# A fused two-block layer on one core: the latent-attention head pairs split into rounded high and low parts

## The edit

The queries and keys of a head pair are no longer copied once. For each of the two query tiles and the two key tiles ACT writes a rounded copy and DVE the difference between PSUM and that copy; the third query tile (the 64-wide parts of both heads) is copied by DVE. The turn of that tile and its rotation move from the start of the next iteration to the end of the own one, and the rotated part of each head is stacked on 128 partitions: rounded value in one half, difference in the other. The rotated key is kept as a rounded tile and a difference tile. A score block is five fp32r matmuls of 512 columns in place of two f32 ones. The diff, cut to its core:

```diff
-    uq = [Product(f"uq{j}", mw_uq, 1, 1, 3, 1, "copy1", half=1, width=384, pack="heads", col0=384 * j, dest=Q_SETS[j % 2], banks=4)
+    uq = [Product(f"uq{j}", mw_uq, 1, 1, 3, 1, "heads1", half=1, width=384, pack="heads", col0=384 * j, dest=Q_SETS[j % 2], banks=4)
           for j in range(8)]
-    ukv = [Product(f"ukv{j}", mw_ukv, 1, 1, 4, 2, "copy2", src="ps", col0=GW * j, dest=KV_SETS[j % 2], banks=4) for j in range(8)]
+    ukv = [Product(f"ukv{j}", mw_ukv, 1, 1, 4, 2, "keys2", src="ps", col0=GW * j, dest=KV_SETS[j % 2], banks=4) for j in range(8)]
...
+                elif p.kind == "heads1" and n < 2:
+                    wait_tile(act, p, i, n)
+                    nc.scalar.activation(BIGR[:, p.dest[n], :], PB[p.bank[i, n]][:, 0:T], ACT.Copy).then_inc(heads_high, 1)
+                elif p.kind == "keys2":
+                    wait_tile(act, p, i, n)
+                    if n % 2:
+                        nc.scalar.activation(dest_ap(p, i, n), PB[p.bank[i, n]][:, :], ACT.Copy).then_inc(act_freed, 1)
+                    else:
+                        nc.scalar.activation(rounded(p.dest[n]), PB[p.bank[i, n]][:, :], ACT.Copy).then_inc(heads_high, 1)
...
+                if p.kind == "heads1":
+                    j, bank = uq.index(p), PB[p.bank[i, n]][:, 0:T]
+                    if n < 2:
+                        dve.wait_ge(heads_high, 4 * j + n + 1)
+                        nc.vector.tensor_sub(q_low(j, n), bank, BIGR[:, p.dest[n], :].bitcast(F32)).then_inc(dve_freed, 1)
+                    else:
+                        wait_tile(dve, p, i, n)
+                        nc.vector.tensor_copy(d, bank).then_inc(dve_freed, 1)
+                if p.kind == "keys2":
+                    j, h = ukv.index(p), n // 2
+                    dve.wait_ge(heads_high, 4 * j + h + 3)
+                    if j:
+                        la_pe.wait(dve, "s", j - 1, 2 * h + 1)
+                    nc.vector.tensor_sub(k_low(h), halves(PB[p.bank[i, n]][:, :]), halves(rounded(p.dest[n]).bitcast(F32))).then_inc(dve_freed, 1)
...
-            la_dve.inc(v.tensor_copy(KZ[1][64:128, :], KZ[0][64:128, :]), "kz", 0)
-            la_dve.inc(v.memset(KZ[1][0:64, :], 0.0), "kz", 1)
-            la_dve.wait(dve, "kz", 0)
-            la_dve.inc(v.memset(KZ[0][64:128, :], 0.0), "kz", 2)
+            la_dve.inc(v.tensor_copy(KRH, KRT), "kh")
+            la_dve.wait(dve, "kh")
+            la_dve.inc(v.tensor_sub(KRL, KRT, KRH.bitcast(F32)), "kl")
 
...
-        KZ = [KRT, BIG[:, 74:76, :].rearrange("p a t -> p (a t)")]
+        KRH, KRL = rounded(74), rounded(76)
+        q_low = lambda j, h: XS[:, 12 + 2 * (j % 2), h, 0:T]
+        k_low = lambda h: XS[:, 15, :, 0:T] if h == 0 else BIGR[:, 47:65:17, :]
+        q_rope = lambda j, h: XS[:, 13, h, 0:T] if j < 7 else BIGR[:, 44 + h, :]
...
-                    la_dve.wait(pe, "r3", a)
+                    la_dve.wait(pe, "ql", a, 1)
                 else:
                     la_act.wait(pe, "v", a, 0)
-                pe.matmul(bank[:, :], tile(q_of(a)[h])[:, qt * P:(qt + 1) * P], k_of(a, h), start=True, stop=False)
-                la_pe.inc(pe.matmul(bank[:, :], tile(q_of(a)[2])[:, qt * P:(qt + 1) * P], KZ[h], start=False, stop=True),
-                          "s", a, u)
+                rows_ = slice(qt * P, (qt + 1) * P)
+                q_hi, q_lo, k_hi = BIGR[:, q_of(a)[h], rows_], q_low(a, h)[:, rows_], rounded(KV_SETS[a % 2][2 * h])
+                pe.matmul(bank[:, :], q_hi, k_hi, start=True, stop=False)
+                pe.matmul(halves(bank[:, :]), q_hi, k_low(h), start=False, stop=False)
+                pe.matmul(bank[:, :], q_lo, k_hi, start=False, stop=False)
+                pe.matmul(bank[:, :], q_rope(a, h)[:, rows_], KRH, start=False, stop=False)
+                la_pe.inc(pe.matmul(bank[:, :], q_rope(a, h)[:, rows_], KRL, start=False, stop=True), "s", a, u)
+
+            def turn_rope(j):
+                pe.wait_ge(dve_freed, uq[j].free0 + 3)
+                if j:
+                    la_act.wait(pe, "e", j - 1, 2)
+                la_pe.inc(pe.matmul(PB[5][:, 0:T], ROT, tile(q_of(j)[2]), start=True, stop=True), "rot", j)
 
...
-                    pe.wait_ge(act_freed, uq[a].free0 + 3)
-                    pe.wait_ge(act_freed, ukv[a].free0 + 4)
-                    if a:
-                        la_act.wait(pe, "e", a - 1, 2)
-                    la_pe.inc(pe.matmul(PB[5][:, 0:T], ROT, tile(q_of(a)[2]), start=True, stop=True), "rot", a)
+                    pe.wait_ge(dve_freed, ukv[a].free0 + 2)
+                    pe.wait_ge(act_freed, ukv[a].free_act0 + 2)
...
+                if products_on:
+                    turn_rope(j)
                 product(ukv, 3)
...
-                    act_evac(act, uq[j], 0, 2)
...
+            def rope(j):
+                x = tile(q_of(j)[2])
+                la_pe.wait(dve, "rot", j)
+                dve_rope(dve, x, PB[5][:, 0:T], ("r1", "r2", "r3"), (j,))
+                st.wait(dve, "r3", j)
+                own = [slice(64 * h, 64 * h + 64) for h in range(2)]
+                for h in range(2):
+                    st.inc(v.tensor_copy(q_rope(j, h)[own[h], :], x[own[h], :]), "qh", j, h)
+                st.wait(dve, "qh", j, 1)
+                for h in range(2):
+                    st.inc(v.tensor_sub(q_rope(j, h)[own[1 - h], :], x[own[h], :], q_rope(j, h)[own[h], :].bitcast(F32)),
+                           "ql", j, h)
+
...
-                if att:
-                    la_pe.wait(dve, "rot", a)
-                    dve_rope(dve, tile(q_of(a)[2]), ("r1", "r2", "r3"), (a,))
-                    if a % 2:
-                        dve_last_gates(dve, a // 2)
+                if att and a % 2:
+                    dve_last_gates(dve, a // 2)
                 if on:
                     dve_evac(dve, uq[j], 0, 0)
                     dve_evac(dve, uq[j], 0, 1)
@@ -3112,6 +3163,8 @@
                     dve_unit(dve, UNITS[ukv[0].name, 0, 0][0])
                     dve_unit(dve, UNITS[ukv[0].name, 0, 0][1])
                 if on:
+                    dve_evac(dve, ukv[j], 0, 0)
+                if on:
                     dve_unit(dve, UNITS[uq[j].name, 0, 0][0])
                 if att:
                     probs(a, 1)
@@ -3125,11 +3178,15 @@
                     probs(a, 2)
                     output(a, 1)
                     maxima(a, 3)
+                if on:
+                    dve_evac(dve, ukv[j], 0, 2)
                 if 0 < j < 8:
                     dve_unit(dve, UNITS[ukv[j].name, 0, 0][0])
                 if att:
                     probs(a, 3)
                     output(a, 2)
+                if on:
+                    rope(j)
                 if 0 < j < 8:
                     dve_unit(dve, UNITS[ukv[j].name, 0, 0][1])
```

More of the change, by code:

```diff
@@ L59, in plan @@
         p.chunk0, p.tile0 = chunk, tile
-        p.freed = "act" if p.kind in ("copy1", "copy2", "grp", "gain1", "gain2") else "dve"
-        p.free0 = count[p.freed]
+        by_act = {"copy1": range(4), "copy2": range(4), "grp": range(4), "gain1": range(4), "gain2": range(4), "keys2": (1, 3)}
+        p.freed = ["act" if n in by_act.get(p.kind, ()) else "dve" for n in range(p.tiles)]
+        p.free0, p.free_act0 = count[p.freed[0]], count["act"]
         chunk += p.chunks * p.groups
@@ L72, in plan @@
                     bank = 2 * (i % 2) + n // 2
-                    count[p.freed] += 1
+                    count[p.freed[n]] += 1
                     p.bank[i, n], p.bank_wait[i, n] = bank, None if n % 2 else last.get(bank)
                     if n % 2:
-                        last[bank] = (p.freed, count[p.freed])
+                        last[bank] = (p.freed[n], count[p.freed[n]])
                     continue
@@ L231, in build @@
         BIG = sb("big", [P, NB, T])
+        BIGR = nc.alloc_sbuf_tensor_at("big_rounded", [P, NB, T], F32R, offset=nc.sbuf_base - NB * T * 4)
         XS_AT = nc.sbuf_base
@@ L263, in build @@
         gate_ready, resid = sem("gate_ready"), sem("residual_step")
+        heads_high = sem("heads_high")
         ada_loaded = [sem("ada_loaded0"), sem("ada_loaded1")]
@@ L332, in packed, with rounded @@
             return [lambda buf, raw: buf[:, :, 0:p.width]]
+        def rounded(t):
+            return BIGR[:, t:t + 2, :].rearrange("p a t -> p (a t)")
         def act_high(act, p, i, j):
@@ L2780, in dve_latents @@
             la_pe.wait(dve, "kr")
-            dve_rope(dve, KRT[:, 0:T], ("kr1", "kr2", "kr3"), ())
+            dve_rope(dve, KRT[:, 0:T], PB[5][:, 0:T], ("kr1", "kr2", "kr3"), ())
             la_dve.wait(dve, "kr3")
-            la_dve.inc(v.tensor_copy(KZ[1][64:128, :], KZ[0][64:128, :]), "kz", 0)
-            la_dve.inc(v.memset(KZ[1][0:64, :], 0.0), "kz", 1)
-            la_dve.wait(dve, "kz", 0)
-            la_dve.inc(v.memset(KZ[0][64:128, :], 0.0), "kz", 2)
+            la_dve.inc(v.tensor_copy(KRH, KRT), "kh")
+            la_dve.wait(dve, "kh")
```

(29 more changed lines are left out.)

## What the kernel has to compute

```python
q = (rms_norm_2(c_q, q_norm) @ w_uq).reshape(B, L, MLA_HEADS, QK_NOPE_DIM + QK_ROPE_DIM)
q_nope, q_rope = q[..., :QK_NOPE_DIM], q[..., QK_NOPE_DIM:]
kv = (rms_norm_2(c_kv, kv_norm) @ w_ukv).reshape(B, L, MLA_HEADS, QK_NOPE_DIM + V_HEAD_DIM)
k_nope, v = kv[..., :QK_NOPE_DIM], kv[..., QK_NOPE_DIM:]
...
s = (jnp.einsum('bqhd,bkhd->bhqk', q_nope, k_nope)
     + jnp.einsum('bqhr,bkr->bhqk', q_rope, k_rope)).astype(jnp.float32) * MLA_SCALE
p = jax.nn.softmax(s, axis=-1).astype(v.dtype)
return jnp.einsum('bhqk,bkhd->bqhd', p, v)
```

## Where the time went without the edit

| what | value |
|---|---|
| time, median of 3 | 1804.32 us (1799.71 to 1804.89) |
| the profiled execution: its time, its span | 1802.71 us, 1800.9 us |
| busy over the span: PE, DVE, ACT | 1711.9 us (95%), 1281.5 us (71%), 789.6 us (44%) |
| chain that ended last, by engine | PE 64%, DVE 8%, ACT 3% |
| 1590 to 1620 us (inside the pairs), busy of 30 us: PE, DVE, ACT | 30.00, 19.74, 14.54 us |
| granted TensorE clock there | 1.00 of full speed |
| first and last score product (L2905) starts | 1466.3 us, 1703.3 us |

### One profiled run, no edit

One profiled execution on the slowest core, in us unless ns is written; L12 is line 12 of the kernel. 1 busy time (PEld: TensorE's weight loads), 2 busy tenths in 40 slices (PEclk: granted clock), 3 DMA queues, 4 the chain that ended last, 5 costly groups with the idle time before them and its releaser, 6 DMA issues.

```text
span 1800.9 us, 25487 instructions
## 1 busy us (share of the span) xinstructions
PE 1711.9 (95%) x10020; PEld 1464.9 (81%) x10020; DVE 1281.5 (71%) x2051; ACT 789.6 (44%) x1247; POOL 7.3 (0%) x14
## 2 busy tenths in 40 slices
PE   6699999999999799999999999999899989999897
PEld 5688888989989698888888878889898977777676
DVE  5799968568656668786887788775885566666444
ACT  6333366635555543323332223325454454454343
POOL 0000000000000000000000000000000010000000
PEclk9799999999999999999999999999999999999999
DMA  8488865647676354354555547552352464444343
GB/s 309 155 267 278 264 195 184 206 138 251 205 285 214 129 178 140 117 169 135 187 187 187 187 143 231 187 188 71 127 178 87 126 223 129 135 129 141 105 161 121
DMA packets 167984, 317.31 MB, mean 176 GB/s; under 512 B 14636, under 2 KB 22968, under 8 KB 167352
## 3 DMA queue, kind: packets, MB, share of 16 engines
q1 hardware_dynamic: 161440, 307.80, 51.7%
q10 hardware_dynamic: 5720, 5.78, 1.0%
q0 software_dynamic: 704, 2.10, 0.4%
HBM read 313.54 MB, written 2.10 MB: 175 GB/s over the span
## 4 chain that ended last, share of the span: by engine, by line
PE 64%; DVE 8%; ACT 3%; issue 1%; DMA 1%; ACTq 0%; DVEq 0%; SPq 0%
PE bank L598 16%; PE bank L599 16%; PE bank L600 16%; DVE w_low L353 3%; PE bank L3177 2%; PE bank L3179 2%; PE bank L3178 2%; PE bank L2905 1%; PE bank L2538 1%; PE bank L2906 1%; PE bank L2925 1%; ACT w_high L343 1%; DVE big L784 1%; PE bank L506 1%; PE bank L2916 1%
## 5 line engine op out<-in xcount | busy, mean ns | idle before, releaser
L600 PE MATMUL bank<-operand,w_low 128*128 128x256 f32 (+2 forms) x2384 | 752.1, 315 | 0.0
L598 PE MATMUL bank<-operand,w_high 128*128 128x256 f32 (+2 forms) x1952 | 647.0, 331 | 50.7 <-DVE w_low L353 42.0
L599 PE MATMUL bank<-operand,w_high 128*128 128x256 f32 (+2 forms) x1952 | 632.5, 324 | 0.0
L343 ACT ACTIVATE w_high<-raw 128x1024 fp32r<-128x1024 f32 (+4 forms) x416 | 394.7, 981 | 421.4 <-PE bank L600 185.4
L353 DVE TENSOR_TENSOR w_low<-raw,w_high 128x1024 fp32r<-128x1024 f32 (+4 forms) x416 | 453.0, 1128 | 161.3 <-ACT w_high L343 158.7
L600 PEld LDWEIGHTS bank<-operand,w_low 128*128 128x128 f32 x2384 | 457.9, 192 | 27.9
L598 PEld LDWEIGHTS bank<-operand,w_high 128*128 128x128 f32 x1952 | 376.7, 193 | 97.6 <-issue 34.3
L599 PEld LDWEIGHTS bank<-operand,w_high 128*128 128x128 f32 x1952 | 377.2, 193 | 30.0 <-issue 2.4
L471 DVE SCALAR_TENSOR_TENSOR ada_acc<-ada_raw,silu_c,ada_acc 128x512 f32<-128x512 f32 x478 | 328.5, 747 | 9.8 <-DMA ada_raw<-in_ada_w 7.3
L596 PE MATMUL bank<-operand,w_high 128*128 128x512 f32 x432 | 150.8, 395 | 0.0
L598 PE MATMUL bank<-operand_small,w_high 128*128 128x512 f32 (+1 forms) x304 | 119.5, 393 | 7.1 <-DVE big L451 2.6
(11 more groups left out here) (400 smaller groups left out, 1707.3 us busy)
## 6 DMA issues: line engine op xcount, KB each, us to landing
ada_raw<-in_ada_w SPq DMA_DIRECT2D x192, 512.0 KB, 4.1
raw<-in_w_in SPq DMA_DIRECT2D x96, 512.0 KB, 5.1
raw<-in_pool_w_in SPq DMA_DIRECT2D x64, 512.0 KB, 5.4
raw<-in_mla_w_in SPq DMA_DIRECT2D x48, 512.0 KB, 4.4
raw<-in_w_out SPq DMA_DIRECT2D x32, 512.0 KB, 5.2
raw<-in_pool_w_out SPq DMA_DIRECT2D x32, 512.0 KB, 5.5
raw<-in_mla_w_out SPq DMA_DIRECT2D x32, 512.0 KB, 4.3
raw<-in_xa_wkv SPq DMA_DIRECT2D x16, 512.0 KB, 6.2
```

The source lines that it names most:

```text
L343: ins = nc.scalar.activation(view(HI[:, slot, ks, :], False), view(RAW[:, slot, ks, :], True), ACT.Copy)
L598: pe.matmul(out_, hi, x[:, 0, :], start=first, stop=False, skip_group_check=True)
L599: pe.matmul(out_, hi, x[:, 1, :], start=False, stop=False, skip_group_check=True)
L600: return pe.matmul(out_, lo, x[:, 0, :], start=False, stop=last, skip_group_check=True)
```

## Forecast, written ahead of the run

PE was taken to set the pace, busy 30.00 of 30 us; its 18 us saving was expected to be eaten by DVE's new waits (+3 us over seven iterations, 2.3 us kept in the last attention): 1802 us, range 1789 to 1816.

## Measured

Change in run time: +0.45%.

The changed kernel takes 1812.13 us, median of 5 (1809.6 to 1812.66), against 1804.32 us before (1799.71 to 1805.24, 5 runs). The ratio is 1.0045, 95% interval 1.003 to 1.006: slower by about 8 us. The profiled executions differ by more, 1812.66 to 1802.71 us.

The account below looks back on a forecast made before the run.

Parts of the forecast that it names:

- a way to slower: Semaphore delays left out of the forecast lengthen DVE's loop by another 1.5 us an iteration, about 1813 us; chance of slower 0.29.
- DVE's loop: DVE's fixed order of work and waits with ACT and PE, followed once round: 30.5 to 31 us an iteration against about 30.
- TensorE's saving: Score blocks on PE: five rounded products cost 1.15 us in place of 1.72, 0.57 us a block, 18 us for 32.
- The added DVE work: Per head pair, DVE gets differences, 256-column and half-height operations, some 4 us; its load becomes 24 of 28 us.
- The first new wait: Before the division of block 1, DVE waits for ACT: probabilities about 3 us later, where PE had some 1.5 us spare.
- The iteration itself: One head pair's turn of the loop, claimed to take 30.5 to 31 us against about 30 before.
- +3 us over seven iterations: The summed loss of the longer iterations in the head-pair stage, claimed as 3 us in all.
- already stood on DVE: The first iteration of the head pairs was said to be paced by DVE before the change; no separate size given.
- the last attention: The final pair's attention, with no products of its pair beside it, was to keep its 2.3 us saving.
- that for the output of block 3: Rotation and stacking, about 2.9 us, before the last accumulation steps delay block 3's output, ACT's copies, query differences and block 0's maximum.

## Looking back

### Why the prediction was wrong

The forecast was 1802 us, no change; measured were 1812.13 us against 1804.32 us, slower by 0.45% (interval 0.3 to 0.6%). The time lies in the stated range of 1789 to 1816 us, but it moved, where no change was forecast. The prediction also named a way to slower, at about 1813 us: semaphore delays that lengthen DVE's loop by another 1.5 us an iteration. That this is near the measured time is luck. DVE's loop came out no longer than predicted (iterations 2 to 6 took 30.36 us on average, where 30.5 to 31 us were predicted).

**The main cause.** The five rounded products free 0.56 us of TensorE a score block, 18 us in all, but they need some 3.5 us more of DVE's work a head pair (its busy time over the whole kernel rose from 1281.5 to 1309.1 us), and most of it was put in front of things that TensorE waits for. DVE and its exchange with ACT became the pace: iterations of 30.05 and 30.84 us in place of 29.66 us, and 7.5 us more from the first pair to the last. Three executions with the full clock in all iterations give the two parts, counted from the first maximum of the first pair to the last maximum of the last one. The kernel before (with matmuls without use in TensorE's gaps) took 235.05 us. With all the work of the change added but the f32 score products kept it took 247.58 us: the added work and its waits alone cost 12.5 us. With the rounded products too (and the gaps filled) it took 240.26 us: they gave back 7.3 of their 18 us. That leaves 5.2 us of loss in this stretch; over the whole kernel these two with the gaps filled are 7.1 us apart by the medians. With nothing but DVE's last two accumulation steps of an iteration moved ahead of the output of block 2 and the rotation the kernel took 1804.1 us, and with nothing but the division of block 1 moved ahead of the key difference 1803.6 us. Either order by itself brought it to within 0.1% of the kernel before, timed beside it, in place of 0.45%.

**TensorE's saving: right.** 0.57 us a block was forecast, 0.56 us measured.

**The added DVE work: right.** Some 4 us a pair were forecast. The rows give two key differences of 0.69 us, two query differences and one copy of 0.42 us, two half-height copies in 0.61 us and two half-height differences in 0.87 us, 4.1 us by durations. Instructions that follow each other overlap a little, and by busy time it is 3.5 us (27.6 us over eight pairs). The Trainium skill (VectorE: DVE Perf Modes, "Why PSUM operands drop a tier") says that an f32 operation with an operand in PSUM gets no faster mode. The trace agrees for the copy: 256 columns take 417 ns out of PSUM, and 288 ns within SBUF in the half-height copies. It was no loss for the differences: with both operands in SBUF a difference of 512 columns takes 692 ns, out of PSUM 690 ns. Half the height saved nothing either: 420 ns for 64x256, 419 ns for 128x256.

**The first new wait: right in kind.** The division of block 1 was said to come 3 us later, with 1.5 us to spare on TensorE. It came 5.01 us after the maximum of block 1 in place of 2.29 us. With the division put back ahead of the key difference it stood at 2.29 us again, and the maximum of block 2 behind it came 1.07 us earlier: the rest of the 2.7 us was slack, a little more than forecast.

**The iteration itself: right, its change too small.** Following the loop once round gave 30.5 to 31 us; the iterations 2 to 6 took 30.05 and 30.84 us by turns, 30.36 us on average. But the base was taken as "about 30 us" from the 237 us of the whole stage divided by eight pairs (29.6 us), where these five took 29.66 us before. A step of +0.4 us each was booked, +0.7 us was measured: 3.5 us over iterations 2 to 6.

**The step that failed: the sum of "+3 us over seven iterations", with a first iteration that "already stood on DVE" and would cost nothing.** Measured were +7.5 us over iterations 1 to 7. The +3 us do not follow from the prediction's own loop: 30.5 to 31 us against 30 us is 3.5 to 7 us over seven iterations, and against the measured base of 29.66 us it is 6 to 9 us. The last sum does not close either: 1804.3 us, +3 us, and -2.3 us for the last attention are 1805.0 us, not 1802 us. Iterations 1 and 7 gave +1.9 and +2.1 us. With TensorE's gaps filled in both kernels iteration 1 still gives +0.7 and iteration 7 still +2.05 us. What was missed there, and in iterations 3 and 5 between them, is a third new wait, beside that for the division and that for the output of block 3: TensorE's sum of the modulation weights needs DVE's last accumulation steps, and these now stand behind 3.1 us of rotation and stacking. The prediction named this place, but followed only what DVE does next, not who reads the steps. The kernel before shows no wait of TensorE on them, the changed one 6.6 us in four places, up to 2.0 us each. Iterations 3, 5 and 7 have a fourth one near their start, 1.8 us each, for the difference of the key weights (`w_low`). That the third wait is tight was shown from both sides: the steps moved later made it 13.8 us and the kernel 6 us slower (1818.3 us), moved earlier it vanished and the kernel was 8 us faster, 6.5 us by the ratios. It is not the only place that sets the pace: with the division moved instead, this wait stayed at 6.6 us and the kernel was as fast.

**The last attention: half right.** It was to keep 2.3 us and kept 1.1 us. Nearly no products stand beside it, and with the f32 products put back it took 1.07 us more again, as much as two of its four blocks save. The other two did not show in the time.

**The clock: not foreseen, and not the cause.** In the profiled executions the mean granted clock fell from 0.985 to 0.978, with more time at 1.2 GHz behind TensorE's gaps, and the part from the last maximum to the end is 1.85 us longer. With matmuls without use in front of the long waits the changed kernel fell to 1803.9 us, but the kernel before fell as well, to 1796.8 us, so that 7.1 of the 7.8 us of difference remain, and in the iterations of these two kernels 6.3 of 7.5 us.

### What to carry to other kernels

Work that is taken from the fullest engine and given to another is worth its price only where the other's program order lets it lie in slack: list each thing that the full engine waits for, and see what now stands before it in the other's order. Sum over every consumer, the rare ones too (here a sum of weights in every second iteration), and take the iteration before from marks in the trace, not from a stage divided by its count: against a base that is 0.3 us too long, a loss of 0.8 us reads as 0.5 us. When such a change disappoints, move single instructions of the receiving engine before giving up: two moves, of 1.5 and of 0.7 us of work, each took 6 to 8 us off the kernel here.

### What the runs showed of the hardware

TensorE's clock costs more around this stage than had been thought. The kernel before has gaps of 2.54, 2.69, 2.04 and 2.24 us near the start and the end of the head pairs, and two windows of 4 us at a low clock, 0.59 of full speed behind the second gap and 0.57 where the fourth ends. With 36 rounded matmuls of no use in front of these waits the clock stayed at 1.00 throughout the stage, and the time fell from 1802.6 to 1796.8 us (by 0.2 to 0.5%). The profiled executions place 2.9 us of this: the time from the first pair's first maximum to the second pair's went from 34.47 to 32.91 us, the part from the last maximum to the end from 96.00 to 94.68 us. The Trainium skill (TensorE: Matmul & The Clock Gate, "What's actually happening") says that the clock is throttled by default and that activity releases it. The trace agrees: the fall came behind gaps in which TensorE did nothing, in the changed kernel twice behind a single gap of 1.79 us (ended at 1599.51 us, 0.60 of the full clock from 1600 to 1604 us; ended at 1660.41 us, 0.66 from 1660 to 1664 us), and work that computes nothing kept it off. But such a gap need not bring it: behind one of 1.80 us that ended at 1538.63 us the clock stayed whole.

In the changed kernel two iterations that DVE paces show nothing of a low clock. The one with the window at 0.60 took 30.84 us, and its twin with the full clock 30.84 us as well; the one with the window at 0.66 took 35.30 us, and 35.29 us with the gaps filled. With the division moved ahead, where TensorE waits less for DVE, a low clock does show: the iteration with a window at 0.75 took 30.75 us, its twin 29.49 us.
